# Weight blocks fetched in pairs, and the sample's conv state loaded earlier, in a two-layer hybrid decoder step

**Profile.** One profiled execution on the slowest core, in us unless ns is written; L12 is line 12 of the kernel. 1 busy time (PEld: TensorE's weight loads), 2 busy tenths in 40 slices (PEclk: granted clock), 3 DMA queues, 4 the chain that ended last, 5 costly groups with the idle time before them and its releaser, 6 DMA issues.

```text
span 1973.8 us, 35596 instructions; the slowest of 8 cores (1959.6 to 1973.8 us)
## 1 busy us (share of the span) xinstructions
PE 1916.5 (97%) x12040; PEld 949.5 (48%) x12040; DVE 1012.9 (51%) x1877; ACT 608.5 (31%) x1278; POOL 383.4 (19%) x900
## 2 busy tenths in 40 slices
PE   6999999999999999999998999999999999999997
PEld 2555544444454444444544555444545555544445
DVE  4556564333656564333564657433355665753335
ACT  3454232112551132112562223211145422321113
POOL 1122222111111222111111233111111222321100
PEclk9999999999999999999998999999999999999999
DMA  8867967444435447447698788844454678864422
GB/s 180 127 108 102 154 87 105 78 75 64 64 58 83 62 68 106 76 75 147 100 201 159 134 137 141 129 75 71 70 97 76 118 126 139 146 111 67 74 44 92
DMA packets 112462, 203.67 MB, mean 103 GB/s; under 512 B 17184, under 2 KB 28192, under 8 KB 112160
## 3 DMA queue, kind: packets, MB, share of 16 engines
q0 software_dynamic: 85248, 169.91, 55.1%
q1 hardware_dynamic: 27040, 31.49, 6.1%
HBM read 357.45 MB, written 15.21 MB: 189 GB/s over the span
## 4 chain that ended last, share of the span: by engine, by line
PE 86%; DMA 6%; DVE 4%; ACT 2%; issue 2%; DVEq 0%; SPq 0%; ACTq 0%; POOL 0%; POOLq 0%
PE bank L722 56%; PE bank L713 28%; DMA scr<-st_p 2%; DMA aC<-x_p 1%; DMA y_p<-xT 1%; PE bank L733 1%; DMA ucS<-st_c 1%; DVE hT L1062 1%; PE bank L821 1%; DVE xT L1062 1%; PE bank L864 1%; DMA xT<-x_p 0%; DVE scr L1147 0%; DVE scr L1136 0%; DVE aP L1169 0%
## 5 line engine op out<-in xcount | busy, mean ns | idle before, releaser
L722 PE MATMUL bank<-hT,wring 128*128 128x512 bf16 (+1 forms) x7008 | 1316.9, 343 | 11.7 <-DVE scr L1108 7.2
L722 PEld LDWEIGHTS bank<-hT,wring 128*128 128x128 bf16 x7008 | 590.2, 98 | 658.3 <-issue 21.9
L1246 POOL DMA_DIRECT2D wring<-w_in x352 | 187.8, 543 | 785.2 <-PE bank L713 521.7
L1021 ACT ACTIVATE scr<-bank 128x512 f32<-128x512 f32 (+1 forms) x240 | 125.2, 522 | 551.3 <-PE bank L722 551.3
L1214 DVE TENSOR_TENSOR scr<-bank,scr 128x512 f32<-128x512 f32 x160 | 95.6, 598 | 278.3 <-PE bank L713 275.9
L713 PE MATMUL bank<-mgR,wring 128*128 128x512 bf16 (+2 forms) x832 | 133.5, 320 | 0.6 <-DVE xT L1227 0.6
L713 PE MATMUL bank<-aC,wring 128*128 128x512 bf16 (+1 forms) x640 | 127.8, 343 | 4.1 <-DVE aP L1169 4.1
L713 PE MATMUL bank<-aP,wring 128*128 128x512 bf16 (+1 forms) x640 | 127.3, 342 | 2.4 <-DVE aP L1169 2.4
L1212 DVE TENSOR_TENSOR scr<-bank,scr 128x512 f32<-128x512 f32 (+1 forms) x80 | 47.8, 597 | 155.1 <-PE bank L713 147.3
L713 PE MATMUL bank<-aA,wring 128*128 128x512 bf16 (+1 forms) x640 | 127.3, 342 | 0.0
L713 PEld LDWEIGHTS bank<-mgR,wring 128*128 128x128 bf16 x832 | 73.6, 99 | 58.9 <-issue 0.7
(11 more groups left out here) (131 smaller groups left out, 1602.9 us busy)
## 6 DMA issues: line engine op xcount, KB each, us to landing
wring<-w_in POOLq DMA_DIRECT2D x352, 256.0 KB, 7.1
mgR<-ck POOLq DMA_DIRECT2D x32, 512.0 KB, 7.6
mgR<-cv POOLq DMA_DIRECT2D x32, 512.0 KB, 7.8
wring<-w_kv POOLq DMA_DIRECT2D x32, 256.0 KB, 12.5
wring<-w_bc POOLq DMA_DIRECT2D x32, 256.0 KB, 5.5
wring<-w_bp POOLq DMA_DIRECT2D x32, 256.0 KB, 6.3
wring<-w_ba POOLq DMA_DIRECT2D x32, 256.0 KB, 5.5
wring<-w_o POOLq DMA_DIRECT2D x32, 256.0 KB, 4.7
```

Source lines behind the costliest of these rows:

```text
L722: ins_ = pe.matmul(out, wgt(block_no, kc), hT[:, kc, t.col:t.col + t.n], start=(kc == 0), stop=(kc == KC - 1))
L1021: a.activation(out=sg[:, 0:n], in_=bk(st, 0)[:, 0:n], func=AF.Sigmoid).then_inc(mine, 1)
L1246: g.dma_start(out=wring[:, issued % RING, 0:src.shape[1]], in_=src).then_inc(dsem["W%d" % (issued % RING)], 16)
```

**Starting point.**

| what | value |
|---|---|
| time, median of 3 runs | 1979.31 us (1976.16 to 2151.91) |
| the profiled execution's own time | 1975.35 us |
| its span, slowest core (core 6) | 1973.8 us (cores 1959.6 to 1973.8) |
| TensorE busy (PE) | 1916.5 us, 97% |
| VectorE / ScalarE / GpSimd busy | 1012.9 / 608.5 / 383.4 us |
| chain that ended last | TensorE 86%, DMA 6%, VectorE 4% |
| TensorE idle by the list of its waits | 47.9 us in all; no entry names a weight block |
| 0 to 50 us: TensorE busy, DMA share | 32.15 us, 0.86 |
| 1030 to 1075 us: TensorE busy, clock, DMA share | 37.07 us, 0.86, 0.78 |
| 1075 to 1200 us: the same | 124.98 us, 1.00, 0.80 |
| 1930 to 1974 us: the same | 32.32 us, 0.91, 0.30 |
| queue of GpSimd's loads / SyncE's | 169.91 MB, 55.1% / 31.49 MB, 6.1% |

**Task.**

```python
def layer(x, mem_k, mem_v, conv_prev, pool_prev, pos, ...):
    z = rmsnorm(x, norm_g) @ w_in                       # 1024 -> 11 x 1024
    hc, bc, cc, gc, hp, gp, q, ga, mc, mp, ma = jnp.split(z, idx, axis=-1)
    u = cc * hc
    u_ext = jnp.concatenate([conv_prev, u], axis=1)     # 2 rows of state
    y_conv = conv_w[0] * u_ext[:, 0:t] + conv_w[1] * u_ext[:, 1:1 + t] + conv_w[2] * u_ext[:, 2:2 + t]
    conv_br = (bc * y_conv * silu(gc)) @ w_br_conv
    p_ext = jnp.concatenate([pool_prev, hp], axis=1)    # 15 rows of state
    mixed = causal_multiscale_pool(p_ext, pos)          # windows 2, 4, 8, 16
    pooled = einsum('btgc,gcd->btgd', mixed, pool_w) * pool_scale
    pool_br = (pooled * silu(gp)) @ w_br_pool
    s = einsum('bthd,bmhd->bhtm', qh, mem_k) * 256 ** -0.5      # 4 heads, 256 memories
    att_br = (einsum('bhtm,bmhd->bthd', softmax(s), mem_v) * silu(ga)) @ w_br_att
    merged = sigmoid(mc) * conv_br + sigmoid(mp) * pool_br + sigmoid(ma) * att_br
    return x + merged @ w_out, u_ext[:, -2:], p_ext[:, -15:]
```

**Change tried.**

- A pair of neighbouring blocks is fetched by one transfer (`blk2`) into two neighbouring places of the ring; where the first would fall on the last place of the ring, the two are fetched one by one. The pair has one semaphore, that of its first place, and is issued when both places are free. The blocks are paired in keys and values, attention, conv, pool and the output projection; the merge blocks and the pool's own 256x256 matrices stay single. In conv the pairs are (hc, cc) and (bc, gc).
- The load of the sample's conv state (`stc`) and the copy of the pool state's older rows from input to output (`str`, `st_p`) stand at the head of a sample block, ahead of attention, and no longer between attention and conv.
- In the last block's output projection the sum of the previous tile's norm comes after output block 3 and no longer 2, its multiplications after 4 and 7 and no longer 3 and 6.

```diff
@@ -124,12 +124,20 @@
 def make_plan(ins):
 
     P = Plan()
-    blocks, freed = [], []
+    blocks, freed, twos = [], [], {}
 
     def blk(ap2d):
         blocks.append(ap2d)
         freed.append(None)
         return len(blocks) - 1
+
+    def blk2(ap3d):
+
+        i = len(blocks)
+        if i % RING == RING - 1:
+            return [blk(ap3d[0]), blk(ap3d[1])]
+        twos[i] = ap3d
+        return [blk(None), blk(None)]
 
     def free(ids, st):
         for i in ids:
@@ -213,9 +221,9 @@
     def kv_head(l, J):
         sg = J
         staged = P.dma.get("kvst%d" % sg, 0)
-        w = [blk(ins["w_kv"][l, 2 * J + q]) for q in range(2)]
+        w = blk2(ins["w_kv"][l, 2 * J:2 * J + 2])
         free(w, P.add("kvK", banks=2, pe=2, act=2, dve=2, l=l, J=J, w=w, sg=sg, staged=staged))
-        w = [blk(ins["w_kv"][l, 8 + 2 * J + q]) for q in range(2)]
+        w = blk2(ins["w_kv"][l, 8 + 2 * J:10 + 2 * J])
         free(w, P.add("kvV", banks=2, pe=2, act=2, dve=2, l=l, J=J, w=w, sg=sg, staged=staged))
         P.add("kvs", l=l, J=J, sg=sg, done=P.dma_done("kvst%d" % sg, 3))
 
@@ -231,7 +239,8 @@
     conv_no = [0]
 
     def conv_w(l, j):
-        return [blk(ins["w_in"][l, off // 128 + j]) for off in (OFF_HC, OFF_CC, OFF_GC, OFF_BC)]
+        a, b = blk2(ins["w_in"][l, j:j + 32:16]), blk2(ins["w_in"][l, 8 + j:40 + j:16])
+        return [a[0], a[1], b[1], b[0]]
 
 
     xin = {}
@@ -267,12 +276,12 @@
         prev = {P1a: P0, P1b: P1a, S0: P1b}.get(t)
         if j == 7:
             nsq(t, outs[t.col], "S" if t is S0 else "aA%d" % (t.col // 512))
-        if prev and j == (7 if t is S0 else 2):
+        if prev and j == (7 if t is S0 else 3):
             nsum(prev, "aA%d" % (prev.col // 512))
-        if prev and t is not S0 and j in (3, 6):
-            fins[j] = nmul(prev, None, outs[prev.col], True, 0 if j == 3 else 4, 4 if j == 3 else 8)
-            if j == 6:
-                store_y(prev, 1, [fins[3], fins[6]])
+        if prev and t is not S0 and j in (4, 7):
+            fins[j] = nmul(prev, None, outs[prev.col], True, 0 if j == 4 else 4, 4 if j == 4 else 8)
+            if j == 7:
+                store_y(prev, 1, [fins[4], fins[7]])
         if t is S0 and j == 7:
             nsum(S0, "S")
             store_y(P1b, 1, [nmul(P1b, None, outs[768], True)] * 2)
@@ -284,6 +293,7 @@
 
     for bno, (half, l, sample) in enumerate(BLOCKS):
         win = lambda off, j: ins["w_in"][l, off // 128 + j]
+        win2 = lambda off, j: ins["w_in"][l, off // 128 + j:off // 128 + j + 2]
         tiles = [P0, P1] + ([S0] if sample else [])
         P.ring_of_banks = 7 if sample else 8
         P.next_bank %= P.ring_of_banks
@@ -320,12 +330,14 @@
 
         if sample:
             sample_heads(l)
+            P.add("stc", l=l, done=P.dma_done("ucS"))
+            P.add("str", l=l, src="st_p", after=None, done=P.dma_done("out_st_p%d" % l))
         w_of = {}
         for n_, (t, hh) in enumerate(items):
             if hh not in w_of:
                 if bno == 0:
                     kv_head(0, hh)
-                w_of[hh] = [blk(win(off, 2 * hh + q)) for off in (OFF_Q, OFF_GA) for q in range(2)]
+                w_of[hh] = [i for off in (OFF_Q, OFF_GA) for i in blk2(win2(off, 2 * hh))]
             if t.kind == "S":
                 st = P.add("sq", banks=2, pe=2, act=2, dve=1, l=l, hh=hh, w=w_of[hh])
             else:
@@ -370,9 +382,6 @@
                 P.take(st, "e%d" % q, POOL_SE[q])
 
 
-        if sample:
-            P.add("stc", l=l, done=P.dma_done("ucS"))
-            P.add("str", l=l, src="st_p", after=None, done=P.dma_done("out_st_p%d" % l))
         conv_no[0] = 0
         for j in range(0 if bno else FIRST, 8):
             w = conv_w(l, j)
@@ -412,7 +421,7 @@
 
         for g, t in items:
             if t is P0:
-                w = [blk(win(off, 2 * g + q)) for off in (OFF_HP, OFF_GP) for q in range(2)] + [blk(ins["pool_w"][l, g])]
+                w = [i for off in (OFF_HP, OFF_GP) for i in blk2(win2(off, 2 * g))] + [blk(ins["pool_w"][l, g])]
             at0 = t.kind == "P" and half == 0 and t.col == 0
             sums = (1 if at0 else 2) if t.kind == "P" and g >= 2 else g + 1
             a = P.add("poolA", banks=4, pe=4, act=4, dve=2 * (sums + 1 + (2 if at0 else 0)), pool=2 if t.kind == "S" else 4,
@@ -474,7 +483,7 @@
                     P.add("xpf", t=(P0, P1)[bi], done=P.dma_done("xpf%d" % bi))
 
 
-        w = [blk(ins["w_o"][l, j]) for j in range(8)]
+        w = [i for j in range(0, 8, 2) for i in blk2(ins["w_o"][l, j:j + 2])]
         outs = {}
         for t in (P0, P1a, P1b, S0) if bno == 3 else tiles:
             outs[t.col] = []
@@ -528,7 +537,7 @@
                     nsq(t, o[t.col], "aC" if t is P0 else "aP", lo, lo + 4)
             late.extend([lambda: part((P0, 0)), lambda: part((P0, 4)), lambda: part((P1, 0), (P0, 0)),
                          lambda: part((P1, 4), (P0, 4)), lambda: part(None, (P1, 0)), lambda: part(None, (P1, 4))])
-    return P, blocks, freed
+    return P, blocks, freed, twos
 
 
 def build_program():
@@ -545,7 +554,7 @@
                         ("o_mv", [2, 2, 128, D]), ("o_cvp", [2, 128, KC * 2]), ("o_plp", [2, 128, KC * 15]),
                         ("o_cvs", [2, 128, KC * 32]), ("o_pls", [2, 128, KC, 240])):
         outs[name] = nc.dram_tensor(name, shape, F32, kind="ExternalOutput").ap()
-    P, blocks, freed = make_plan(ins)
+    P, blocks, freed, twos = make_plan(ins)
     of = P.by_kind
 
     es = ExitStack()
@@ -614,8 +623,17 @@
         def bk(st, k=0):
             return banks[st.bk[k]]
 
+        first_of, landed, count = {}, [], {}
+        for i in range(len(blocks)):
+            first_of[i] = i - 1 if i - 1 in twos else i
+            if first_of[i] == i:
+                count[i % RING] = count.get(i % RING, 0) + 16
+                landed.append((i % RING, count[i % RING]))
+            else:
+                landed.append(landed[-1])
+
         def w_landed(i):
-            return dsem["W%d" % (i % RING)], 16 * (i // RING + 1)
+            return dsem["W%d" % landed[i][0]], landed[i][1]
 
         def ended(kind, e, before):
 
@@ -1235,16 +1253,25 @@
 
                 nonlocal issued
                 while issued < min(len(blocks), upto):
-                    src = blocks[issued]
-                    if issued >= RING:
-                        kind, value = freed[issued - RING]
-                        w.wait_ge(sem[(kind, "pe")], value)
+                    n = 2 if issued in twos else 1
+                    if issued + n > upto:
+                        break
+                    for i in range(issued, issued + n):
+                        if i >= RING:
+                            kind, value = freed[i - RING]
+                            w.wait_ge(sem[(kind, "pe")], value)
                     if issued == 0:
                         w.wait_ge(dsem["open0_0"], 16)
                     elif issued == 4 * FIRST:
                         w.wait_ge(dsem["open512_3"], 16)
-                    g.dma_start(out=wring[:, issued % RING, 0:src.shape[1]], in_=src).then_inc(dsem["W%d" % (issued % RING)], 16)
-                    issued += 1
+                    place = issued % RING
+                    if n == 2:
+                        dst, src = wring[:, place:place + 2, :], twos[issued].rearrange("n p k -> p n k")
+                    else:
+                        src = blocks[issued]
+                        dst = wring[:, place, 0:src.shape[1]]
+                    g.dma_start(out=dst, in_=src).then_inc(dsem["W%d" % place], 16)
+                    issued += n
 
             weights(4 * FIRST)
             released = 4 * FIRST - RING
```

**Effect.** The kernel needs nearly the same time, 0.21% less.

| | before | after |
|---|---|---|
| median of 19 runs each | 1979.31 us | 1975.73 us |
| ratio to before, 95% interval | | 0.9979 [0.9972, 0.9986] |
| the profiled execution's time | 1975.35 us | 1975.73 us |
| its cores, lowest to highest | 1959.6 to 1973.8 | 1965.5 to 1974.2 |
| TensorE busy on the slowest core | 1916.5 us (core 6) | 1919.1 us (core 3) |

The kernel got faster by 0.21%, some 4.2 us (0.0021 x 1979.3), where 9.7 were forecast. The interval leaves no doubt of the sign. The medians count all runs, the ratio only the undisturbed ones.

What follows compares the result with a forecast made beforehand. TensorE was taken to bound the kernel, busy for 1916.5 of 1973.8 us. From 1979.3 us, 8.8 for the conv state's stop and 0.9 for the norm gave 1969.6, stated as 1970 us, range 1957 to 1982.

Steps and rivals of the forecast that it cites:

- the class (within 2%): Whole kernel's time: within 2% of before, chance 0.95; faster by over 2% 0.02, slower by over 2% 0.03.
- the stop of TensorE for the sample's conv state: First sample block's conv: loading the state about 100 us earlier removes a 5.87 us stop and 2.9 us of slow matmuls, 8.8 us.
- the pairs lie off the path as long as the ring of sixteen blocks stays ahead: Weight loads: nothing waits for a weight block and a pair costs about the same to issue and land, so no effect.
- a deferred odd block still has more than ten blocks before it: Weight ring: a block issued later because of pairing still has more than ten blocks ahead of it.
- The norm's sum one output block later: End of the kernel: 8 half-width matmuls, 0.9 us, come out of a wait of 2.54 us.
- The sum of both, 9.7 us: Whole kernel: 8.8 us from the conv state's stop and 0.9 from the later norm, taken from 1979.3 us.
- The strongest way to slower: Opening or a block's first attention item: pairs needing both places and blocks cause 5 us waits in four blocks, about 1990 us.

**Why the prediction was wrong.**

Forecast were 1970 us in a range of 1957 to 1982, a gain of 9.3 to 9.7 us. The time, 1975.7, lies within the range, and the sign and the class (within 2%) were right; the gain was 0.21%, 4.2 us.

**The main cause.** The forecast priced the stop of TensorE for the sample's conv state at 8.8 us. With the load of that state moved alone, the kernel gained 3.6 us (ratio 0.9982 [0.9970, 0.9994]) and its mean core 0.8 us, because only some cores have the stop. The second cause is that the pairs of weight blocks, which the forecast put at nothing, took back some 2 us. The change less its pairs took 0.9978 of before, 4.3 us where 9.7 were forecast; beside it, on the same chip, the whole change took 0.9988, 2.4 us, and its slowest core 1970.2 us for 1968.1, its mean core 1965.7 for 1962.9. The third part of the change, the last norm one output block later, gave every core some 2.0 us. On the mean core the sum is nil (-0.8 - 2.0 + 2.9 = +0.1; measured 1965.7 before and after, on one chip). What is left, 2.4 and 4.2 us of the time by the two measurements (0.9988 and 0.9979), is the cut of the slowest cores.

**The stop for the conv state, 8.8 us, was mis-sized as a term of the sum.** The mechanism was right: SyncE issued the load behind a store of y that ended late, and with the load moved the stop was gone on all cores. The size was read from core 6, the slowest of that profile, which stood 5.87 us. Core 1 stood 4.3 us, core 3 0.8, the other five 0.1 at most. The time is that of the slowest of eight cores, and the next ones were only 5.7 to 6.5 us below core 6 (1968.1 and 1967.3 for 1973.8). Had all cores been read and not one, that execution would have given about 6.5 us, with core 3 as the next slowest. The runs gave 3.6, and the stop of one execution is no measure of the others: in the 20 executions of before that this ratio counts, core 6 was the slowest in none, and in the traced execution of the kernel with only the later norm the stop stood on core 2.

**That the pairs lie off the path as long as the ring of sixteen blocks stays ahead failed.** That the ring stays ahead of TensorE held: after the opening no wait for a weight block of over 0.6 us shows on any core of the changed kernel, and in the opening the first pair came last on four cores (a wait of 2.6 to 3.5 us, where VectorE alone makes it 2.5). But the weights share the DMA engines with small loads that the path does need. The pool state of the sample's third group lands 13.8 us after its issue where it took 8.4 to 8.6, and the pool stages of the two sample blocks take 102.3 us by the median core where they took 95.1. On one chip, with pairs and without, it landed after 13.1 and 13.1 us for 10.4 and 9.1, and the stages took 100.2 us for 97.2. The Trainium skill says in "DMA: Bandwidth & Descriptors", section "Issuing engines are not separate DMA queues", that transfers issued by different engines run on the same DMA engines and interleave; the trace agrees: SyncE's load of 120 KB is slowed by what GpSimd issued in the 12 us ahead of it.

**That a deferred odd block still has more than ten blocks before it missed the point.** No wait for that block shows; its deferral hurts others. It moves 256 KB from a quieter time (1171 us; before, the DMA engines of core 3 were 0.63 busy from 1175 to 1189 us) into the burst at 1192 us (1.02 from there to 1204 us), ahead of the pool state's loads at 1203 us. With just those two pairs fetched singly, all else as changed, these loads landed after 11.2 and 10.8 us, the two stretches that wait for them were back at 8.4 and 9.5 us (from 10.0 and 11.0), and the kernel came to 0.9970 [0.9957, 0.9982] of before. Its mean core was 2.5 us below before, where it was 2.8 below without any pair and level with all of them: the two pairs are nearly all of what the pairs cost. (These are two jobs on the chip; before has a mean core of 1965.7 us in both.) Fetching the two singly takes away both their wait and their double size, and the two were not tested apart; but the other 156 pairs kept the double size, and what is left for them, 0.3 us of the mean core, is within the noise.

**The norm's sum one output block later, put at 0.9 us out of a wait of 2.54, was priced too low.** The whole wait went, the stretch at 1.2 GHz that followed went with it (88 matmuls in 5.81 us for 7.59), and 1.9 us of new waits for VectorE came; 2.0 us are left by the trace.

**The sum of both, 9.7 us, was not reached without the pairs either.** The kernel with both moves and no pairs took 0.9978 of before, 4.3 us (interval 2.6 to 6.1). The two moves measured alone give 7.3 us if their ratios are added, but their intervals are as wide (1.2 to 5.9 and 1.8 to 5.7); whether the gains overlap on the slowest core or one was measured too high is not shown.

**The strongest way to slower,** a wait for the weights of 5 us in each of four blocks, did not come: the worst was the first wait of the opening, 3.5 us for 2.5 on one core. The pairs' loss came by way of another transfer, the load of the pool state.

The Trainium skill's rule in "DMA: Bandwidth & Descriptors", section "Bandwidth", is to batch transfers to 1 MiB or more. The pairs went half that way, to 512 KB, and it did not help here: the bytes on GpSimd's queue stayed at 169.9 MB and its share at 54.9 for 55.1%, and only GpSimd's own busy time fell, from 383.4 to 331.2 us, while no entry in TensorE's list of waits before named a weight block.

**What to carry to other kernels.**

Price a stop on every core's trace before it goes into a sum: what counts is how far the slowest core falls to the next ones, and a fix on one or two cores is worth at most that; and trace more than one execution, since the stop may stand on another core in the next. When the grouping of transfers is changed, ask which small load lies behind the moved burst, and not only whether the big stream stays ahead of its reader. A group that must wait for its last free place hands its load to a later, busier moment; split the groups that straddle such a boundary.

**What the runs showed of the hardware.**

- A short stop of TensorE cost more than its length here: before, the stop of 5.87 us was followed by 32 matmuls in 9.81 us, and the same number takes 6.92 at 2.4 GHz. At the end of the kernel 88 matmuls took 7.59 us after a stop of 2.54 us, with a granted clock of 0.63 in their first 3.7 us, and 5.81 without the stop.
- The eight cores run the same program and differ by some 9 to 14 us within one execution (1959.6 to 1973.8 before). A part of it is stops for transfers that land late on some cores (5.87 us on core 6, 4.3 on core 1, 0.8 or less on the others); the rest was not traced to a cause. The core that was slowest changed from run to run: of 13 runs of the changed kernel each of cores 2, 6 and 7 was it three times, and cores 1, 3, 4 and 5 once each.
- GpSimd's issue of a pair of 512 KB takes about 0.7 us and that of 256 KB 0.53 (1.43 us for two pairs, 1.59 for three single blocks), so fewer issues do save its time (busy for 331.2 us in place of 383.4).
